# A decoder block on eight cores: tile 0's attention mix transposed by DMA instead of by TensorE and VectorE, with new instruction orders

**Profile.** How to read it: one execution, slowest core, us unless ns; L and a number is a source line. 1 busy time by engine, 2 the same in 40 slices (tenths; PEclk the granted TensorE clock), 3 DMA queues, 4 the chain that set the end, 5 groups by cost and what they waited for, 6 DMA issues and landing times.

```text
span 261.4 us, 5090 instructions; the slowest of 8 cores (259.3 to 261.4 us)
## 1 busy us (share of the span) xinstructions
PE 244.2 (93%) x1637; PEld 118.0 (45%) x1637; DVE 147.4 (56%) x250; ACT 176.5 (68%) x270; POOL 87.6 (34%) x94
## 2 busy tenths in 40 slices
...
GB/s 179 264 249 208 178 208 186 170 198 93 165 284 148 125 142 239 234 275 159 0 40 58 66 112 31 181 203 12 3 130 3 20 227 192 197 181 163 4 180 235
DMA packets 23787, 38.82 MB, mean 149 GB/s; under 512 B 14288, under 2 KB 14960, under 8 KB 23617
## 3 DMA queue, kind: packets, MB, share of 16 engines
...
## 4 chain that ended last, share of the span: by engine, by line
PE 73%; ACT 11%; issue 7%; DVE 4%; DMA 3%; POOL 1%; ACTq 0%; SPq 0%; DVEq 0%; POOLq 0%
PE BB L536 29%; PE BB L686 17%; PE BB L595 10%; PE BS L630 3%; DMA xb<-xh 3%; PE BO L650 3%; PE BB L605 2%; ACT L756 2%; ACT hn L778 2%; PE BB L527 1%; ACT PT L865 1%; PE BB L532 1%; DVE hn L894 1%; DVE PT L979 1%; PE BB L612 1%
## 5 line engine op out<-in xcount | busy, mean ns | idle before, releaser
L536 PE MATMUL BB<-hT,win 128*128 128x512 bf16 x408 | 96.1, 379 | 0.5 <-ACT lnb L855 0.4
L686 PE MATMUL BB<-wout,mixT 128*128 128x512 bf16 x256 | 61.4, 379 | 0.2 <-DVE mixT L958 0.2
L536 PEld LDWEIGHTS BB<-hT,win 128*128 128x128 bf16 x408 | 38.0, 97 | 45.5 <-issue 5.2
L865 ACT ACTIVATE PT<-BS 128x1024 bf16<-128x1024 f32 x32 | 32.7, 1023 | 25.0 <-PE BS L630 16.8
L756 ACT ACT_TABLE_LOAD x36 | 46.2, 1283 | 2.6 <-PEq L235 2.0
L1136 POOL TENSOR_TENSOR mixt<-og,sga 128x512 bf16<-128x512 f32 x16 | 23.0, 1436 | 64.5 <-DVE og L994 58.7
L1118 POOL TENSOR_TENSOR pta<-uT 128x527 f32<-128x527 f32 x16 | 18.2, 1135 | 78.4 <-ACT uT L827 47.4
L979 DVE TENSOR_TENSOR PT<-PT,cstf 128x1024 bf16<-128x1024 bf16 x32 | 26.5, 832 | 20.9 <-ACT PT L865 20.7
L686 PEld LDWEIGHTS BB<-wout,mixT 128*128 128x128 bf16 x256 | 23.8, 98 | 27.4 <-issue 2.5
L595 PE MATMUL BB<-win,hT 128*128 128x512 bf16 x128 | 30.7, 379 | 1.5 <-ACT lnb L855 1.1
L929 DVE SCALAR_TENSOR_TENSOR qTn<-BB,cstf,lnb 128x512 bf16<-128x512 f32 x16 | 12.0, 750 | 25.0 <-ACT lnb L858 24.9
...
## 6 DMA issues: line engine op xcount, KB each, us to landing
...
```

The costliest lines, as they stand in the source:

```text
L536: ins = h.matmul(bank[:, 0:T], win[:, j, k, :], H[:, k, 0:T], start=(k == 0), stop=(k == 7))
L686: ins = h.matmul(bank[:], mixT[src % 2][:, m, b * 128:(b + 1) * 128], wout[:, m, nh * 512:(nh + 1) * 512], start=(m == 0), stop=(m == 7))
L865: h.activation(out=PT[(n - 1) % NPT][:].rearrange("p h q -> p (h q)"), in_=scores(step[1], step[2]), func=AF.Exp, scale=0.125).then_inc(s_ ...
```

**Starting point.**

| | before |
|---|---|
| median of 3 runs | 263.07 us (262.82 to 263.16) |
| the profiled execution's own time | 262.9 us |
| span of its slowest core | 261.4 us |
| spans of the eight cores | 259.3 to 261.4 us |
| TensorE busy | 244.2 us (93%) |
| ScalarE busy | 176.5 us (68%) |
| VectorE busy | 147.4 us (56%) |
| GpSimd busy | 87.6 us (34%) |
| DMA | 38.82 MB, mean 149 GB/s |

**Computes.**

```python
def _project(x, norm_w, w_in, q_norm_w, k_norm_w):
    z = _rms(x, norm_w) @ w_in              # 1024 -> 2304
    ...                                     # q (8x64), k (2x64), v (2x64), g_a, u, g_p (512 each)
    return _rms(q, q_norm_w), _rms(k, k_norm_w), v, g_a, u, g_p
def _sink_attn(q, k, v, q_pos, k_pos, sinks):     # window of 128, blocks of 128 queries
    s = jnp.einsum('bqkgd,bskd->bkgqs', q, k).astype(jnp.float32) * (HEAD_DIM ** -0.5)
    ...
    p = jax.nn.softmax(jnp.concatenate([s, sink], axis=-1), axis=-1)[..., :-1]
    return jnp.einsum('bkgqs,bskd->bqkgd', p.astype(v.dtype), v)
def _pool(u_ext, pos0, w_pool, pool_scale):
    ...                                     # per group of 128 channels: mean of the last 2, 4, 8 or 16 rows, minus the row
    y = jnp.einsum('btgc,gcd->btgd', d, w_pool.astype(jnp.float32)).reshape(B, T, D_POOL)
    return (y * pool_scale.astype(jnp.float32)).astype(u_ext.dtype)
def _merge(x, attn_o, g_a, pool_o, g_p, w_out):
    mixed = jnp.concatenate([attn_o * jax.nn.silu(g_a), pool_o * jax.nn.silu(g_p)], axis=-1)
    return x + mixed @ w_out
```

**Patch.** Tile 0's four mix blocks are no longer transposed by steps tr.0.0 to tr.0.3 of TensorE and te.0.0 to te.0.3 of VectorE but by td.0.0 to td.0.3 in SyncE's list, the same DMA transpose as for tiles 1 and 2. The code of the steps is untouched: only ORDER and LOADS differ. All five lists and the banks are arranged anew, throughout the kernel but mostly by a few places; the number of every other step is the same. The diff is cut to the load order, the first third of TensorE's list, the first part of VectorE's, and the whole lists of GpSimd and SyncE.

```diff
-LOADS = [('x', 4), ('w', 0), ('x', 5), ('x', 6), ('w', 3), ('x', 9), ('w', 4), ('x', 7), ('w', 2), ('w', 6),
-         ('w', 5), ('x', 8), ('w', 1), ('w', 8), ('c', 0), ('w', 7), ('wp', 0), ('wo', 0), ('wo', 1),
-         ('wo', 5), ('wo', 7), ('wo', 2), ('wo', 6), ('wo', 4), ('wo', 3)]
+LOADS = [('x', 4), ('w', 0), ('x', 5), ('x', 6), ('w', 3), ('w', 4), ('w', 2), ('x', 7), ('w', 5), ('w', 6),
+         ('c', 0), ('x', 9), ('x', 8), ('w', 1), ('w', 7), ('wo', 7), ('w', 8), ('wp', 0), ('wo', 4),
+         ('wo', 1), ('wo', 2), ('wo', 0), ('wo', 5), ('wo', 6), ('wo', 3)]
 ORDER = {
     "PE": """
-        warm.1.5 warm.5.4 xt.0@0 warm.3.5 xt.1@1 warm.0.6 warm.6.5 xt.2@2 z1.0.1@3 xt.3@0 xt.4@1 z1.0.0@2
-        z1.h.0@0 z.h.0 z.0.0 z.0.1 nrm.0.0@1 nrm.h.0@3 z1.0.6@1 z.0.6 z1.0.7@3 nrm.0.6@2 z.0.7 xt.5@0 z1.0.8@2
-        nrm.0.7@0 z.0.8 z1.0.9@1 xt.6@0 nrm.0.8@3 z.0.9 z1.0.5@0 z1.0.4@3 z.0.4 z1.h.1@2 z.0.5 z.h.1 nrm.0.9@3
-        ga1.0.1@0 ga1.0.2@2 ga1.0.3@3 ga.0.2 ga1.0.0@1 ga.0.1 ga.0.0 z1.h.2@2 sc.0.0 z.h.2 z1.0.2@0 z1.0.3@1
-        ga.0.3 z.0.3 z.0.2 pv.0.0 sc.0.1 z1.0.14@3 z.0.14 z1.1.1@2 pv.0.1 z1.0.16@1 z.0.16 z1.0.17@3 z.0.17
-        xt.7@0 xt.8@1 pp.0.0@3 sc.0.2 z1.0.15@0 z.1.1 pp.0.1@1 tr.0.0@3 sc.0.3 z.0.15 z1.1.9@3 z.1.9 xt.9@2
-        pv.0.2 pp.0.2@0 z1.1.15@1 sc.0.4 nrm.1.9@0 z.1.15 z1.1.2@2 pv.0.3 ga1.1.0@0 z1.1.16@3 z.1.16 ga.1.0
-        hist.0@1 tr.0.1@3 sc.0.5 z1.1.5@0 pv.0.4 hist.1@3 z.1.5 z.1.2 z1.1.3@1 pp.0.3@3 pv.0.5 z.1.3 sc.0.6
-        out1.0.0.0@2 z1.1.4@3 z.1.4 tr.0.2@0 sc.0.7 out1.0.0.1@1 out.0.0.0 out.0.0.1 ga1.1.1@0 ga.1.1
-        out1.0.1.1@3 out1.0.1.0@2 pp.1.1@1 out.0.1.0 z1.1.17@0 ga1.1.2@1 pv.0.6 pv.0.7 ga.1.2 out1.0.2.1@2
-        z.1.17 pp.1.2@1 out.0.1.1 out1.0.2.0@0 out.0.2.0 tr.0.3@1 out.0.2.1 z1.2.6@3 z.2.6 z1.2.3@1 pp.1.3@0
-        z.2.3 z1.1.8@2 nrm.2.6@0 z1.1.0@1 z.1.0 z.1.8 nrm.1.0@0 z1.2.2@3 z.2.2 z1.2.8@0 nrm.1.8@1 z.2.8 z1.2.5@3
-        z1.1.6@1 nrm.2.8@2 z.2.5 z.1.6 z1.2.7@2 nrm.1.6@0 z.2.7 out1.0.3.0@3 z1.1.7@0 nrm.2.7@1 out.0.3.0 z.1.7
-        out1.0.3.1@1 nrm.1.7@3 z1.2.17@2 out.0.3.1 ga1.1.3@3 ga.1.3 kt.0@0 sc.1.0 z1.2.4@1 z.2.4 z1.1.14@3
 ...
+        warm.6.5 xt.0@0 warm.0.6 xt.1@1 xt.2@2 warm.1.5 warm.5.4 z1.0.1@3 xt.3@0 warm.3.5 xt.4@1 z1.0.0@2 z.0.0
+        z1.h.0@0 z.h.0 z.0.1 nrm.0.0@1 nrm.h.0@3 z1.0.6@1 z.0.6 z1.0.7@3 nrm.0.6@2 xt.5@0 z.0.7 z1.0.8@0
+        nrm.0.7@2 z.0.8 z1.0.9@1 xt.6@2 nrm.0.8@3 z.0.9 z1.0.4@2 z.0.4 z1.0.5@3 z1.h.1@0 z.h.1 z.0.5 ga1.0.2@2
+        nrm.0.9@0 ga.0.2 ga1.0.1@3 ga1.0.3@0 ga1.0.0@1 ga.0.1 ga.0.0 ga.0.3 sc.0.0 z1.h.2@2 z.h.2 z1.0.3@3 z.0.3
+        sc.0.1 z1.0.2@1 z1.0.14@0 z.0.2 z1.1.1@3 z.0.14 pv.0.0 z1.0.16@2 pv.0.1 z1.0.17@1 z.0.16 z.0.17 xt.7@2
+        xt.8@0 z1.0.15@1 sc.0.2 pp.0.0@2 z.1.1 z1.1.9@0 z.0.15 z.1.9 sc.0.3 pp.0.1@3 xt.9@2 pv.0.2 pp.0.2@1
+        z1.1.15@3 z1.1.2@1 nrm.1.9@2 z.1.15 pv.0.3 sc.0.4 z1.1.16@2 z.1.16 ga1.1.0@0 ga.1.0 hist.0@3 sc.0.5
+        hist.1@2 pp.0.3@0 z.1.2 z1.1.5@3 z1.1.3@2 pv.0.4 pv.0.5 sc.0.6 z.1.3 z.1.5 z1.1.4@0 z.1.4 out1.0.0.0@1
+        out1.0.0.1@2 sc.0.7 ga1.1.1@0 out.0.0.0 out.0.0.1 ga.1.1 pp.1.1@3 out1.0.1.1@1 out1.0.1.0@2 z1.1.17@0
+        pv.0.6 pv.0.7 out.0.1.0 z.1.17 ga1.1.2@3 ga.1.2 out.0.1.1 out1.0.2.1@0 pp.1.2@2 out1.0.2.0@3 out.0.2.0
+        z1.2.6@2 out.0.2.1 z.2.6 z1.2.3@1 pp.1.3@3 nrm.2.6@0 z.2.3 z1.1.0@3 z.1.0 z1.1.8@1 z.1.8 nrm.1.0@0
+        z1.2.2@2 z.2.2 z1.2.8@0 nrm.1.8@2 z1.1.6@3 z.2.8 z1.2.5@2 nrm.2.8@1 z.2.5 z.1.6 z1.2.7@1 nrm.1.6@0 z.2.7
+        out1.0.3.0@2 z1.1.7@0 nrm.2.7@3 z.1.7 out.0.3.0 out1.0.3.1@3 out.0.3.1 nrm.1.7@2 z1.2.17@1 ga1.1.3@2
+        ga.1.3 sc.1.0 z1.2.4@0 z.2.4 z1.1.14@3 z.1.14 kt.0@2 z.2.17 sc.1.1 z1.2.15@0 z1.2.16@3 z.2.16 z.2.15
 ...
     "DVE": """
-        xh.0 xe.0 xh.1 xh.2 xe.1 xe.2 xh.3 xh.4 xe.3 xe.4 xh.5 nq.0.0 xh.6 nq.h.0 xe.5 nq.0.6 nq.0.7 xe.6 nq.0.8
-        nq.0.9 xh.7 mk.0.0 xh.8 mk.0.1 pd.0.1 eb.0.0 pd.0.0 xe.7 xe.8 pp.0.0 mk.0.2 te.0.0 xh.9 pd.0.2 pp.0.1
-        pp.0.2 mk.0.3 xe.9 nq.1.9 eb.0.1 mk.0.4 pd.0.3 te.0.1 hist.0 hist.1 mk.0.5 xh.10 pp.0.3 eb.0.2 mk.0.6
-        xh.11 te.0.2 mk.0.7 pd.1.1 out.0.0.0 out.0.0.1 pd.1.0 xh.12 pp.1.1 out.0.1.0 xh.13 eb.0.3 pd.1.2 pp.1.2
-        out.0.1.1 te.0.3 out.0.2.0 out.0.2.1 pd.1.3 pp.1.3 nq.2.6 nq.1.0 nq.1.8 xh.14 nq.2.8 nq.1.6 xh.15
-        out.0.3.0 nq.2.7 nq.1.7 pd.2.1 out.0.3.1 mk.1.0 kt.0 mk.1.1 eb.1.0 kt.1 pp.1.0 mk.1.2 pd.2.0 xh.16
 ...
+        xh.0 xh.1 xe.0 xh.2 xe.1 xe.2 xh.3 xh.4 xe.3 xe.4 xh.5 nq.0.0 nq.h.0 xh.6 xe.5 nq.0.6 nq.0.7 xe.6 nq.0.8
+        xh.7 nq.0.9 xh.8 mk.0.0 mk.0.1 pd.0.1 pd.0.0 eb.0.0 xe.7 xe.8 xh.9 pp.0.0 mk.0.2 pd.0.2 pp.0.1 pp.0.2
+        xe.9 mk.0.3 nq.1.9 pd.0.3 eb.0.1 hist.0 mk.0.4 hist.1 mk.0.5 pp.0.3 xh.10 eb.0.2 mk.0.6 xh.11 mk.0.7
+        pd.1.1 out.0.0.0 out.0.0.1 xh.12 pd.1.0 pp.1.1 xh.13 out.0.1.0 pd.1.2 eb.0.3 pp.1.2 out.0.1.1 out.0.2.0
+        pd.1.3 out.0.2.1 pp.1.3 nq.2.6 nq.1.0 xh.14 nq.1.8 nq.2.8 xh.15 nq.1.6 out.0.3.0 nq.2.7 nq.1.7 out.0.3.1
+        pd.2.1 kt.0 mk.1.0 mk.1.1 eb.1.0 kt.1 pp.1.0 pd.2.0 mk.1.2 pp.2.1 xh.16 xh.17 mk.1.3 out.1.0.0 pd.2.2
 ...
     "POOL": """
-        ps.0.1 ps.0.0 eb.0.0 ps.0.2 ps.0.3 eb.0.1 uh.1 eb.0.2 ps.1.1 ps.1.0 ps.1.2 eb.0.3 ps.1.3 uh.2 ps.2.1
-        ps.2.0 eb.1.0 ps.2.2 ps.2.3 eb.1.1 uh.3 ps.3.1 eb.1.2 ps.3.0 eb.1.3 ps.3.2 ps.3.3 eb.2.0 eb.2.1 eb.2.2
+        ps.0.1 ps.0.0 eb.0.0 ps.0.2 ps.0.3 uh.1 eb.0.1 eb.0.2 ps.1.1 ps.1.0 ps.1.2 ps.1.3 uh.2 eb.0.3 ps.2.1
+        ps.2.0 eb.1.0 ps.2.2 ps.2.3 eb.1.1 uh.3 ps.3.1 ps.3.0 eb.1.2 ps.3.2 eb.1.3 ps.3.3 eb.2.0 eb.2.1 eb.2.2
         eb.2.3 eb.3.0 eb.3.1 eb.3.2 eb.3.3
     """,
     "SP": """
-        ld.10 sld ld.11 xr0 ld.12 xd.10 ld.13 xd.11 ld.14 xd.12 ld.15 xd.13 ld.17 ld.16 out.0.0.1 out.0.1.1
-        out.0.2.1 old.5 old.4 old.1 old.7 xd.15 xd.14 td.1.0 xd.16 xd.17 out.0.3.1 td.1.1 old.3 old.0 out.1.0.1
-        fin_kv old.2 td.1.2 td.1.3 oldp old.6 td.2.0 out.1.1.1 out.s.0.1 td.2.1 out.1.2.1 td.2.2 out.1.3.1
-        td.2.3 out.2.0.1 out.2.3.1 out.2.2.1 out.3.0.1 out.3.1.1 out.2.1.1 snk fin_u snu out.3.2.1 out.3.3.0
-        out.3.3.1
+        sld td.0.0 ld.13 ld.10 xr0 td.0.1 ld.11 ld.12 xd.10 xd.11 ld.15 td.0.2 ld.14 ld.16 xd.12 xd.13 ld.17
+        td.0.3 out.0.0.1 out.0.1.1 out.0.2.1 old.5 old.4 xd.14 old.7 xd.15 td.1.0 old.3 xd.16 old.1 xd.17 old.0
+        out.0.3.1 td.1.1 fin_kv td.1.2 oldp old.2 td.1.3 old.6 out.1.0.1 out.1.1.1 td.2.0 td.2.1 out.s.0.1
+        out.1.2.1 fin_u td.2.2 snk out.1.3.1 out.2.0.1 td.2.3 out.2.3.1 snu out.2.2.1 out.3.0.1 out.3.1.1
+        out.2.1.1 out.3.2.1 out.3.3.0 out.3.3.1
     """,
 }
 
```

More of the change, by code:

```diff
@@ L76 @@
-        z.1.17 pp.1.2@1 out.0.1.1 out1.0.2.0@0 out.0.2.0 tr.0.3@1 out.0.2.1 z1.2.6@3 z.2.6 z1.2.3@1 pp.1.3@0
-        z.2.3 z1.1.8@2 nrm.2.6@0 z1.1.0@1 z.1.0 z.1.8 nrm.1.0@0 z1.2.2@3 z.2.2 z1.2.8@0 nrm.1.8@1 z.2.8 z1.2.5@3
-        z1.1.6@1 nrm.2.8@2 z.2.5 z.1.6 z1.2.7@2 nrm.1.6@0 z.2.7 out1.0.3.0@3 z1.1.7@0 nrm.2.7@1 out.0.3.0 z.1.7
-        out1.0.3.1@1 nrm.1.7@3 z1.2.17@2 out.0.3.1 ga1.1.3@3 ga.1.3 kt.0@0 sc.1.0 z1.2.4@1 z.2.4 z1.1.14@3
-        z.1.14 sc.1.1 z1.2.16@0 z1.2.15@1 z.2.17 z.2.15 pv.1.0 z.2.16 pv.1.1 pp.1.0@3 kt.1@1 sc.1.2 z1.2.14@2
@@ new lines @@
+        z1.2.2@2 z.2.2 z1.2.8@0 nrm.1.8@2 z1.1.6@3 z.2.8 z1.2.5@2 nrm.2.8@1 z.2.5 z.1.6 z1.2.7@1 nrm.1.6@0 z.2.7
+        out1.0.3.0@2 z1.1.7@0 nrm.2.7@3 z.1.7 out.0.3.0 out1.0.3.1@3 out.0.3.1 nrm.1.7@2 z1.2.17@1 ga1.1.3@2
+        ga.1.3 sc.1.0 z1.2.4@0 z.2.4 z1.1.14@3 z.1.14 kt.0@2 z.2.17 sc.1.1 z1.2.15@0 z1.2.16@3 z.2.16 z.2.15
+        pv.1.0 pv.1.1 pp.1.0@2 kt.1@3 sc.1.2 z1.2.1@0 z1.2.14@1 pp.2.1@3 sc.1.3 z.2.1 z.2.14 pv.1.2 sc.1.4
+        ga1.2.0@2 ga.2.0 out1.1.0.0@3 out1.1.0.1@0 out.1.0.0 pp.2.0@2 sc.1.5 pv.1.3 out.1.0.1 pp.2.2@1 z1.3.1@3
@@ new lines @@
+        sc.1.6 z1.3.0@2 z.3.1 z.3.0 z1.2.0@0 nrm.3.0@1 pv.1.4 pv.1.5 z.2.0 z1.3.4@3 pp.2.3@1 z.3.4 sc.1.7
+        z1.3.16@1 z.3.16 z1.3.17@2 z.3.17 z1.3.3@1 nrm.2.0@3 z.3.3 z1.3.9@2 z.3.9 z1.3.6@3 nrm.3.9@1 z1.3.14@0
+        z.3.6 z.3.14 nrm.3.6@1 zt.s@2 zk.s@1 pv.1.6 ga1.2.1@3 z1.3.2@1 z.3.2 ga.2.1 tt.s@2 tk.s@0 z1.3.7@1 z.3.7
+        nrm.s.0@3 pv.1.7 ga1.2.2@3 snk@0 nrm.3.7@2 ga.2.2 z1.3.8@0 ga1.2.3@2 ga.2.3 z.3.8 pps@1 ssc@3
+        out1.1.1.0@2 z1.2.9@1 nrm.3.8@3 out.1.1.0 z.2.9 z1.3.5@3 nrm.2.9@2 z.3.5 z1.3.15@0 spv@23 sc.2.0 z.3.15
@@ new lines @@
+        out1.1.1.1@1 sc.2.1 out.1.1.1 fin_u@2 pv.2.0 out.s.0.1@3 pv.2.1 sc.2.2 out1.1.2.0@1 out1.1.3.0@0
+        out.1.2.0 sc.2.3 out1.1.2.1@3 pv.2.2 out.1.2.1 pv.2.3 sc.2.4 out1.1.3.1@1 ga1.3.0@3 out.1.3.0 sc.2.5
+        out1.2.0.0@2 ga.3.0 out.1.3.1 pv.2.4 sc.2.6 pv.2.5 out1.2.0.1@0 out.2.0.0 out.2.0.1 pp.3.3@3 sc.2.7
+        pp.3.1@1 out1.2.1.0@2 out.2.1.0 out1.2.1.1@0 pv.2.6 pv.2.7 sc.3.0 out.2.1.1 out1.2.2.0@1 sc.3.1 pp.3.2@2
+        out.2.2.0 pv.3.0 sc.3.2 out1.2.2.1@0 out.2.2.1 sc.3.3 pp.3.0@3 pv.3.1 ga1.3.1@1 out1.2.3.0@2 out.2.3.0
@@ L96 @@
+        pv.3.2 sc.3.4 out1.2.3.1@3 pv.3.3 out.2.3.1 sc.3.5 ga1.3.2@2 tr.3.0@0 ga.3.2 sc.3.6 pv.3.4 ga.3.1
```

(32 more changed lines are left out.)

4 lines of the change are left out of this document (added).

**Forecast.** The prediction took TensorE to bound the kernel and counted only the removed transposes: 263.07 - 1.55 = 261.5 us, in a range of 259.6 to 263.9 us. VectorE's saved copies, freed banks and the reordered start counted nothing.

**After the run.** The kernel now needs 2.3% more time.

The changed kernel took 269.63 us (median of 6 runs, 267.88 to 272.02), against 263.12 us for the kernel before beside it. The ratio is 1.0228, with a 95% interval of 1.0185 to 1.0271: slower by about 6 us, where 1.6 us less was forecast. The profiled execution took 270.45 us; its cores span 261.1 to 268.9 us, where those of before spanned 259.3 to 261.4 us: the cores have come apart. Ratios leave disturbed executions out and medians don't, so a ratio can differ by some tenths of a per cent from the quotient of two medians.

What follows compares the result with a forecast made beforehand.

Steps and rivals of the forecast that it cites:

- TensorE bounds the kernel: Whole kernel: TensorE busy 244.2 of 261.4 us, idle only 1.2 us of 39 between 65 and 104 us.
- The size of the removed work: Tile 0's mix: 16 of 32 transposes leave TensorE; the 32 cost 3.1 us, so half is about 1.55 us.
- nearly one for one: Between 65 and 104 us: TensorE work taken out, about 1.55 us, should shorten the span by nearly as much.
- the reordered start: Start of the kernel: same dummy products and same chain of rows, so counted as zero.
- the latency of tile 0's DMA transposes: Four new DMA transposes, 3 to 6 us each; mix made from 58.99 us, first w_out product at 83.3 us, so hidden.
- the held loads of tile 2: Two tile 2 loads come some 6 to 18 us later behind SyncE's waits; said to mostly fit, few us to spare.
- The stated risk: Late tile 2 load or transpose, or late weight group: TensorE waits 2 to 3 us more, 264.3 us; slower's chance 0.18.

**Why the prediction was wrong.**

**The main cause.** The change moved one step of SyncE's list that has nothing to do with tile 0: the mix transpose of tile 2's block 1 went ahead of the sample rows' store and of the residual load behind that store. SyncE stands in front of a step whose mix GpSimd finishes at 214.8 us, while the store behind it was ready at 206.4 us; on core 3 the residual load goes out at 219.54 instead of 211.12 us, and TensorE, whose bank is freed only by the sum with that residual, idles for 2.4 to 5.1 us, by core. With that single step put back the changed kernel took 265.92 us (ratio to the kernel before 1.0078, was 1.0228); with that single step moved in the kernel before it took 269.01 us (1.0194), tile 0 left on TensorE. Both ways, one word is worth 4 to 5 us of the 6 us lost.

**The clock behind it.** The wait is only part of the price. On core 3 the 12 products after the wait of 5.1 us last 5.13 us at a granted clock of 0.50, the 1.2 GHz level; on core 7, which waited 2.4 us, they last 2.75 us at 2.4 GHz:

```profile
226.09 5.13 PE L686 MATMUL BB<-wout,mixT 128*128 128x512 bf16 x12 [5.10 <-DVE yb L1018]
```

```profile
220.51 2.75 PE L686 MATMUL BB<-wout,mixT 128*128 128x512 bf16 x12 [2.41 <-DVE yb L1018]
```

That is 2.4 us more, and 7.5 us in all, where core 3 spans 8.4 us more than before (268.9 against 260.5 us). The second cause below adds 2.1 us, and an earlier start, told in the points below, takes back about 1.1 us. The Trainium skill, page TensorE: Matmul & The Clock Gate, section What's actually happening, says that the clock follows how busy the array has been, with the half rate as the idle state; the trace agrees, with 1.00 before the wait, 0.50 after it on core 3, and 1.00 from 215 to 235 us on the two cores that waited least.

**The second cause.** The head of SyncE's list was also rearranged. Two row loads are held there behind tile 0's second mix transpose: on core 3 they go out at 76.98 us, where they went out at 66.4 and 70.0 us. Two others go out just ahead of the last row transposes of tile 2; the last of these took 5.55 us to land, TensorE waited 2.1 us for it at 101 us on core 3, 2.0 to 2.2 us on five of the eight cores, and 1.1 us on a sixth. With the moved step and the head both put back in the order of before, and the four new DMA transposes left in, the time fell from 265.92 us, with the step alone put back, to 263.28 us (0.9964). With the step put back and only the latter two loads moved behind the row transposes, the kernel took 269.13 us (1.0242): that ended that wait and made a later one of 4.3 us, so the order of the head as a whole costs the time and not that pair by itself.

Point by point:

- That TensorE bounds the kernel and each idle microsecond of it counts was right.
- The size of the removed work was right: 16 transposes are 1.5 us. That it shortens the span "nearly one for one" was wrong. With tile 0's transposition alone moved to DMA, the stretch from 60 to 105 us took 44.10 us, against 44.23 us: waits for VectorE's results (for a bank, for half of the mix, for the input of the pool products) grew by 0.79 us, the rest shows in no listed wait, and the kernel took 265.81 us (1.0049, 1.0014 to 1.0084), no gain. Even with both SyncE orders mended the gain is 0.36%, about 1 us, and the next point has another source for it.
- That the reordered start is worth nothing was wrong, though it was a smaller term and it helped. TensorE's list holds the same 64 steps ahead of the transposition of row block 8 in both kernels. The 16 products of row blocks 7 and 8 begin at 58.3 to 60.1 us before and at 57.3 to 58.5 us in the changed kernel, 1.3 us earlier by the medians of the cores. In the kernel with tile 0's transposition alone moved, which keeps the old start, the median is 58.9 us, and in the one with both orders put back, which has the new start, 57.8 us. So the 1 us that the latter gains fits the start as well as the transposes; no run took the new start alone. The two rows, on core 3, before and after:

```profile
59.56 1.06 PE L497 MATMUL BB<-cstf,hn 128*128 128x128 bf16 x16
```

```profile
58.50 1.09 PE L497 MATMUL BB<-cstf,hn 128*128 128x128 bf16 x16
```

- That the latency of tile 0's DMA transposes would be hidden was right: TensorE waited for none of them on any core, and the kernel with both orders put back keeps all four and is at 0.9964.
- That the held loads of tile 2 would fit "with a few us to spare" was wrong. The stated risk, a late load or transpose of tile 2 that makes TensorE wait 2 to 3 us, came true at about 2.1 us, on five of eight cores. With the moved step put back, TensorE also waited 1.2 to 1.8 us on four cores for ScalarE, which had stood behind a held load. The risk's time, 264.3 us, was still too low, since it was the smaller cause.
- The step that failed most was one that was never taken. Everything was summed between 65 and 104 us, where the change is named to act, and the rest of the rearranged lists was put at nothing without a reason; it cost 4 to 5 us. The diff showed td.2.1 ahead of out.s.0.1 in plain sight, and the trace of before had the times to price it (core 0): the sample rows' stores went out at 209.27 us and the residual load at 212.37 us, and the mix transpose that now stands ahead of them at 215.66 us. Exchanged, that puts the load at about 220 us, and it took 5.45 us to land in the changed kernel, on the path of the engine that bounds it.
